# Zeroing, mixer loads, main-step heads and the order of the expert stage in a two-layer diffusion step, rearranged

## The diff under test

It has five parts.

1. In layer 0's projection ScalarE no longer zeroes the whole of y_table after base_x and base_y; only the nine chunk places that may stay unused (4.6 of 12.8 MB) are zeroed, after the last silu of the projection.
2. SP's list in the mixer: after_pair is split into load_after and store_after. In the front steps the load of the next unit stands right behind front_out(s+1) and ahead of base_load(s+1), of the bt, bl and qk loads, of the scatter and the x and y loads; in the main steps it stands ahead of the scatters and of qk_load, and bl_load ahead of x_load. base_load(3) gets a wait for the first group of inverses.
3. The head of each mixer main step: the statistics, exponentials and normalising of the pair before move from the end of the previous step to the head, the next scores move between T1 and XX of level 1, and the turn of that pair from behind T1 to behind XX and YY of level 0. The first direction's product with the state (ks) moves ahead of T1L.
4. In the tail, one packed number per expert (8 times its first chunk plus the number of chunks less one) is made in place of two.
5. In the experts each engine reads that one register instead of three. TensorE's chunk is: second half of gate, all turning of the next tokens, up, first half of the next chunk's gate with the turning of hid after its second and third q, down. x_hi and x_lo are made in halves, and the order of ScalarE's and VectorE's lists follows: ScalarE splits piece 0 between warm-up and Silu, VectorE copies y after piece 3 in place of piece 2. The semaphores that release the weight buffers follow the new order.

```diff
-                    dst = A.y_table.rearrange("(p c) n -> p (c n)", p=P).rearrange("p (m n) -> p m n", n=ZERO)
-                    act.dma_start(dst, G.zero[:, :].unsqueeze(1).to_broadcast([P, MAXC * D // ZERO, ZERO])).then_inc(G.y_zero, 16)
...
                 load_ln_exp(act)
+                if l == 0:
+                    spare = A.y_table[NE * P:MAXC * P, :].rearrange("(p c) n -> p (c n)", p=P).rearrange("p (m n) -> p m n", n=ZERO)
+                    act.dma_start(spare, G.zero[:, :].unsqueeze(1).to_broadcast([P, (MAXC - NE) * D // ZERO, ZERO])).then_inc(G.y_zero, 16)
                 act.wait_ge(s_["silu_done"], CT)
...
-    def after_pair(self, sp, n):
+    def load_after(self, sp, n):
 
         if 1 <= n < len(self.todo):
             sp.wait_ge(self.done, n)
             self.load(sp, n)
+
+    def store_after(self, sp, n):
+
         if 2 <= n < len(self.todo) + 2:
             sp.wait_ge(self.ready, n - 1)
             self.store(sp, n - 2)
...
                 def base_load(s):
                     sp.wait_ge(s_["bt_out"], 32 * (s + 1))
+                    if s == 3:
+                        sp.wait_ge(s_["inv_done"], 1)
...
                 for s in range(FRONT):
                     qk_store(s)
+                    if s + 1 < FRONT:
+                        front_out(s + 1)
+                    units.load_after(sp, s)
+                    if s + 1 < FRONT:
+                        base_load(s + 1)
...
                 for s in range(NT):
                     m = FRONT + PER * s
+                    units.load_after(sp, m)
                     if s < 2:
                         scatter(2 * s + 1)
                         scatter(2 * s + 2)
-                    units.after_pair(sp, m)
+                    units.store_after(sp, m)
                     if s + 1 < NT:
                         bt_load(s + 1)
+                        bl_load(s + 1)
                         x_load(s + 1)
-                        bl_load(s + 1)
                         y_load(s + 1)
-                    units.after_pair(sp, m + 1)
+                    units.load_after(sp, m + 1)
+                    units.store_after(sp, m + 1)
...
+                    units.load_after(sp, m + 2)
                     if s + 1 < NT:
                         qk_load(s + 1)
-                    units.after_pair(sp, m + 2)
+                    units.store_after(sp, m + 2)
...
-                        if v == 0:
-                            turn(m - 1)
+                        if v == 1:
+                            next_scores(m)
                         for d in range(2):
...
                         if v == 0:
-                            next_scores(m)
+                            turn(m - 1)
+                    if s == 0:
+                        pe.wait_ge(s_["s_zero"], 1)
+                    if s == 1:
+                        pe.wait_ge(s_["s_in"], 16)
+                    pe.wait_ge(s_["x_done"], lev(s, LV - 1, 0))
...
-                exps(FRONT - 1)
...
                         if v == 0:
+                            exps(m - 1)
                             take(m - 1)
...
-                    exps(m + 2)
+                exps(PAIRN - 1)
                 take(PAIRN - 1)
...
-                stats(FRONT - 1)
-                norm(FRONT - 1)
 
                 for s in range(NT):
                     tt, st, m = tiles(s), 0 if s == 0 else 1, FRONT + PER * s
                     sc = lambda a, d: col(a[:, d, tt[d], :])
+                    stats(m - 1)
...
                         if v == 0:
+                            norm(m - 1)
                             stats(m)
...
-                    stats(m + 2)
-                    norm(m + 2)
+                stats(PAIRN - 1)
+                norm(PAIRN - 1)
...
-                ch.link(dve.tensor_scalar(R.chunks[:, :], tmp2[:, 0, :], 1.0 / P, None, ALU.mult))
+                ch.link(dve.scalar_tensor_tensor(out=R.pack[:, :], in0=tmp2[:, 0, :], scalar=1.0 / P, in1=base8[:, :],
+                                                 op0=ALU.mult, op1=ALU.add))
...
-                n = eng.value_load(R.chunks[0:1, bass.ds(e, 1)], min_val=1, max_val=NT)
-                base = eng.value_load(R.base[0:1, bass.ds(e, 1)], min_val=0, max_val=MAXC - 1)
-                with eng.If(n > 1):
+                pack = eng.value_load(R.pack[0:1, bass.ds(e, 1)], min_val=0, max_val=8 * MAXC - 1)
+                more, base = pack & 7, pack >> 3
+                with eng.If(more > 0):
                     with eng.Fori(0, NT - 1) as c:
-                        with eng.If(n > c + 1):
+                        with eng.If(more > c):
                             chunk(e, nc.s_assert_within(base + c, 0, MAXC - 1), False, final)
-                chunk(e, eng.value_load(R.last[0:1, bass.ds(e, 1)], min_val=0, max_val=MAXC - 1), True, final)
+                chunk(e, nc.s_assert_within(base + more, 0, MAXC - 1), True, final)
...
+                def gate_head(e, k, between):
+
+                    pe.wait_ge(x_lo_done, k * 2 + 1)
+                    pe.wait_ge(w_lo_done, e * PIECES + 1)
+                    for q in range(4):
+                        mm = gate(q)
+                        if q in between:
+                            between[q]()
+                    mm.then_inc(g_half, 1)
...
-                    pe.wait_ge(x_lo_done, k + 1)
+                    pe.wait_ge(x_lo_done, k * 2 + 2)
+                    pe.wait_ge(w_lo_done, e * PIECES + 2)
+                    for q in range(4, KD):
+                        mm = gate(q)
+                    mm.then_inc(g_p, 1)
+                    turn(k + 1)
                     pe.wait_ge(hid_done, k * 2 + 1)
-                    for n, done in ((0, g_p), (1, u_p)):
-                        for q in range(KD):
-                            j = 2 * n + q // 4
-                            if q % 4 == 0:
-                                pe.wait_ge(w_lo_done, e * PIECES + (j + 1))
-                            at = slice(q * P, (q + 1) * P)
-                            mm = product(G.ps[:, n, :], x_hi[:, at], x_lo[:, at], j, q % 4 * FF, q == 0, q == KD - 1)
-                            if last and q == 3:
-                                mm.then_inc(half_used, 1)
-                        mm.then_inc(done, 1)
-                    turn(k + 1, 0, 4)
-                    hid_turn(k, 0)
-                    turn(k + 1, 4, 6)
-                    hid_turn(k, 1)
-                    turn(k + 1, 6, KD)
-                    pe.wait_ge(ya, k + 1)
-                    pe.wait_ge(yd, k + 1)
+                    for q in range(KD):
+                        if q % 4 == 0:
+                            pe.wait_ge(w_lo_done, e * PIECES + (3 + q // 4))
+                        mm = up(q)
+                        if q % 4 == 3:
+                            mm.then_inc((u_half, u_p)[q // 4], 1)
+                    if last and final:
+                        hid_turn(k, 0)
+                        hid_turn(k, 1)
+                    else:
+                        pe.wait_ge(sg_done, k + 1)
+                        gate_head(e + 1 if last else e, k + 1, {1: lambda: hid_turn(k, 0), 2: lambda: hid_turn(k, 1)})
+                    pe.wait_ge(y_done, k + 1)
+                    pe.wait_ge(y_low, k + 1)
...
                     act.activation(warm[:, :], G.eps[:, :], ACT.Silu)
+                    next_hi(0)
                     act.wait_ge(g_p, k + 1)
                     act.wait_ge(hid_done, k * 2 + 1)
                     act.activation(sg[:, :], G.ps[:, 0, :], ACT.Silu).then_inc(sg_done, 1)
-                    for j in range(3):
-                        next_hi(j)
-                    act.wait_ge(y_p, k * 2 + 1)
+                    if not (last and final):
+                        act.wait_ge(xt_p, k + 3)
+                        act.wait_ge(u_half, k + 1)
+                        take(0)
+                    next_hi(1)
+                    if not (last and final):
+                        act.wait_ge(u_p, k + 2)
+                        take(1)
+                    act.wait_ge(y_p, k + 1)
                     for m in range(2):
                         act.wait_ge(ht_p, k * 2 + (m + 2))
                         act.activation(h_hi[:, m * HQ * P:(m + 1) * HQ * P], hid_turned(m), ACT.Copy).then_inc(h_hi_done, 1)
-                    take(k + 1)
-                    next_hi(3)
+                        next_hi(2 + m)
                     next_hi(4)
-                    act.wait_ge(y_p, k * 2 + 3)
+                    act.wait_ge(y_p, k + 2)
                     act.wait_ge(y_out, k * 16 + 16)
-                    act.activation(y[:, 0:512], G.ps[:, 5, :], ACT.Copy).then_inc(ya, 1)
+                    act.activation(y[:, 0:512], G.ps[:, 5, :], ACT.Copy).then_inc(y_done, 1)
                     next_hi(5)
-                    act.wait_ge(ya, k + 2)
-                    act.wait_ge(yd, k + 2)
+                    act.wait_ge(y_done, k + 2)
+                    act.wait_ge(y_low, k + 2)
...
```

(14 more changed lines are left out.)

93 lines of the change are left out of this document (43 added, 50 removed).

## The computation

```python
def reference(x_prompt, x_sample, cache_k, cache_v, state_dn, c, c_ctx, w_ada, b_ada, ...):
    for l in range(DEPTH):                                   # 2 layers
        sh1, sc1, gt1, sh2, sc2, gt2 = modulation(cond_ctx, w_ada[l], b_ada[l])
        mix, k_c, v_c, s_c = context_mixer(adaln(xp, norm_attn[l], sh1, sc1), *mix_w)
        xp = residual(xp, gt1, mix)
        xp = residual(xp, gt2, routed_moe(adaln(xp, norm_ffn[l], sh2, sc2), *moe_w))
        ...                                                  # the same for the latent tokens xs
    return (xp, xs, new_k, new_v, new_state)

def gated_delta_chunked(q, k, v, g, beta, s0):
    ...
    sol = lax.linalg.triangular_solve(a_mat + jnp.eye(CHUNK), rhs, left_side=True, lower=True, unit_diagonal=True)
    ...
    def step(S, xs):
        u = u0_c - jnp.einsum('bhck,bhkv->bhcv', w_c, S)
        o = jnp.einsum('bhck,bhkv->bhcv', qd_c, S) + jnp.einsum('bhij,bhjv->bhiv', qk_c, u)
        S = S * gt_c[..., None, None] + jnp.einsum('bhck,bhcv->bhkv', kd_c, u)
        return S, o

def routed_moe(h, router_w, router_bias, w_gate, w_up, w_down):
    ...                                                      # top group, top 2 experts, tokens sorted by expert
    hid = jax.nn.silu(lax.ragged_dot(xs, w_gate, sizes)) * lax.ragged_dot(xs, w_up, sizes)
    y = lax.ragged_dot(hid, w_down, sizes)
```

## The kernel as it stood

| | us |
| --- | --- |
| median of three runs (lowest, highest) | 1961.67 (1961.62, 1964.65) |
| the profiled execution | 1962.44 |
| its span, first to last instruction | 1960.7 |

### One profiled run, no edit

The page is one execution under the profiler, slowest core; times in us unless marked ns, Lnnn a source line. Parts: engine busy times, 40 slices in busy tenths (PEclk is TensorE's granted clock), DMA queues, the critical chain, the costliest instruction groups (busy, mean ns, idle before and its releaser), DMA issues. The chain is left out here.

```text
span 1960.7 us, 33800 instructions
## 1 busy us (share of the span) xinstructions
PE 1669.8 (85%) x12165; PEld 1362.4 (69%) x12166; DVE 1223.3 (62%) x1709; ACT 933.2 (48%) x1419; POOL 214.1 (11%) x373
## 2 busy tenths in 40 slices
PE   3979986898895999999949988778879869999992
PEld 0878775787653788888838886767765558888882
DVE  1449543555545986986664972445654478988674
ACT  2234632233322886886544454223332258888651
POOL 0000026111000000000020000631110000000002
PEclk7989998999897999999969999889989979999996
DMA  8295047762304997997553111874113279999764
GB/s 328 75 329 183 1 124 227 222 194 79 117 22 172 370 404 303 368 401 273 225 204 118 44 46 42 223 206 110 45 55 122 96 287 404 395 399 405 304 214 172
DMA packets 198646, 407.14 MB, mean 208 GB/s; under 512 B 89771, under 2 KB 118467, under 8 KB 172935
## 3 DMA queue, kind: packets, MB, share of 16 engines
q1 hardware_dynamic: 164462, 329.26, 47.0%
q10 hardware_dynamic: 25576, 45.40, 6.1%
q0 software_dynamic: 8496, 30.94, 4.3%
HBM read 347.78 MB, written 57.77 MB: 207 GB/s over the span
## 5 line engine op out<-in xcount | busy, mean ns | idle before, releaser
L2288 DVE TENSOR_TENSOR expert_w_lo<-shared,expert_w_hi 128x2048 fp32r<-128x2048 f32 x192 | 430.6, 2284 | 49.2 <-ACT expert_w_hi L2230 47.9
L2230 ACT ACTIVATE expert_w_hi<-shared 128x2048 fp32r<-128x2048 f32 x192 | 359.9, 1910 | 43.6 <-PEq L146 40.7
L2172 PE MATMUL ps<-expert_w_hi,expert_x_hi 128*128 128x512 f32 x592 | 232.9, 393 | 6.6 <-DVE expert_x_lo L2284 6.6
L2174 PE MATMUL ps<-expert_w_hi,expert_x_lo 128*128 128x512 f32 x592 | 232.5, 393 | 0.0
L2173 PE MATMUL ps<-expert_w_lo,expert_x_hi 128*128 128x512 f32 x592 | 232.4, 393 | 0.0
L2172 PEld LDWEIGHTS ps<-expert_w_hi,expert_x_hi 128*128 128x128 f32 x592 | 112.5, 190 | 30.9 <-issue 7.4
L2174 PEld LDWEIGHTS ps<-expert_w_hi,expert_x_lo 128*128 128x128 f32 x592 | 112.4, 190 | 23.6
L2173 PEld LDWEIGHTS ps<-expert_w_lo,expert_x_hi 128*128 128x128 f32 x592 | 112.6, 190 | 23.4
L2208 PE MATMUL ps<-expert_w_hi,expert_hid_hi 128*128 128x512 f32 x296 | 118.5, 400 | 1.0 <-ACT expert_hid_hi L2262 0.5
L2209 PE MATMUL ps<-expert_w_lo,expert_hid_hi 128*128 128x512 f32 x296 | 115.5, 390 | 0.0
L627 PE MATMUL ps<-projection_hT_hi,kvrows_r 128*128 128x256 f32 (+1 forms) x384 | 90.5, 317 | 21.6 <-DVE shared_r L534 21.6
(11 more groups left out here) (374 smaller groups left out, 3438.4 us busy)
## 6 DMA issues: line engine op xcount, KB each, us to landing
shared<-in_w_up SPq DMA_DIRECT2D x64, 1024.0 KB, 8.6
shared<-in_w_down SPq DMA_DIRECT2D x64, 1024.0 KB, 10.5
shared<-in_w_gate SPq DMA_DIRECT2D x64, 1024.0 KB, 6.9
qkv<-in_w_ada SPq DMA_DIRECT2D x20, 1280.0 KB, 6.1
shared<-in_w_in SPq DMA_DIRECT2D x10, 2048.0 KB, 9.4
y_table<-expert_y ACTq DMA_DIRECT2D x37, 512.0 KB
qkvT<-in_w_ada SPq DMA_DIRECT2D x20, 768.0 KB, 8.7
y_table<-zero ACTq DMA_DIRECT2D x1, 12800.0 KB, 54.8
```

What stands on the lines that cost most here:

```text
L2172: pe.matmul(bank, hi, w_hi[:, j, w], start=first, stop=False)
L2174: return pe.matmul(bank, lo, w_hi[:, j, w], start=False, stop=last)
L2230: act.activation(w_hi[:, j, :], raw[:, j, :], ACT.Copy).then_inc(w_hi_done, 1)
L2288: dve.tensor_tensor(w_lo[:, j, :], raw[:, j, :], w_hi[:, j, :].bitcast(F32), ALU.subtract).then_inc(w_lo_done, 1)
```

## A guess before measuring

TensorE was taken to bound the expert stages and to wait in mixer and projection. Zeroing -7.7, front -24, main steps -16 and experts -8 make -55.7, from 1962.4 to 1907 us; own range 1893 to 1921, full range 1888 to 1940.

## On the chip

Run time went down by 1.5%.

| | us |
| --- | --- |
| before, median (lowest, highest) | 1961.95 (1961.62, 1964.65) |
| changed, median (lowest, highest) | 1933.62 (1930.68, 1935.11) |
| ratio, 95% interval | 0.9851 (0.9834 to 0.9868) |
| profiled execution of the changed kernel, its span | 1930.68, 1928.9 |

What follows compares the result with a forecast made beforehand.

Steps and rivals of the forecast that it cites:

- Zeroing: Layer 0's projection: TensorE's 13.2 us wait at L627 becomes about 5.5, -7.7 us; the late smaller zeroing costs 0 to +2.8.
- The front: Mixer steps before the main steps: unit loads issued earlier, -10.5 us in layer 0 and -13.5 in layer 1.
- I take 2.2 us per layer: Mixer front: shorter waits for unit loads keep TensorE's clock up, worth 2.2 us per layer.
- I cost it at nothing: Mixer front: base_load(s+1), inverses, scatters, X(0), Y(0) and qk behind the unit load cost 0; first main step up to 5 us late.
- The unit-loaded main steps: Mixer: three of five main steps per layer are held by unit loads and were given little gain.
- The heads: Mixer main steps: second level 3.5 us earlier, 2 if the clock falls; -6 us in layer 0, -10 in layer 1.
- The experts: Expert stage: chunk period falls from 18.39 to 18.1 us, set by a loop over ScalarE and VectorE; 37 chunks, -8 us.
- the disputed term: Expert chunk start on ScalarE, store of y to table load: 2.69 us shrinks by 1.0; ends -25 and +26 us for the stage.
- the third: Mixer: unit loads push small loads out, first main steps start late, half of 40 us is lost, 1927 us; chance 0.09.
- The first rival: Experts: transfers set the period, which stays at 18.39 us whatever the engines do, 1915 us; chance 0.19.
- The second: Experts: ScalarE's chunk start shrinks by 0.5 us or nothing, loop 18.6 to 19.1 us, 1923 to 1941; chance 0.14.
- The fourth: Experts: Copy and Silu share no table, two more loads per chunk, +96, 2010 us; 0.08 including a mixture of other rivals.

Runs made afterwards that it cites:

- the part alone: The kernel before with only the zeroing changed (nine chunk places zeroed at the projection's end instead of the whole table at its middle): 1957.19 us, ratio 0.9963.
- the scatters' swap: The changed kernel with SP issuing the two scatters ahead of the unit load in main steps 0 and 1, as before the change: 1914.25 us, ratio 0.9758.

## Looking back

### Why the prediction was right or wrong

**Zeroing, right.** -7.7 was forecast, -8.9 came in the profile, and 0.9963 of the whole (7.3 us) from the part alone. The wait at L627 went from 13.2 to 5.5 as worked out; the late issue took 0.57 us, where 2.8 was the other end, and was on no path that the rows show.

**The front: the direction right, both sizes too large, -11.7 up to the first T1 instead of -24.** By the lateness of the loads 8.25 and 11.55 us were to go (with 2.2 the latter makes 13.75, not the 13.5 of the sum); TensorE's waits for units 1 to 4 went from 14.2 to 6.7 and from 19.1 to 9.3, that is by 7.5 and 9.8. This looks closer than it is: 1.7 and 3.3 of it are unit 4's wait in main step 0, whose load had not been late (0.06 and 0.07), so that inside the fronts the waits for units fell by 5.8 and 6.5. What is missing is in "the two of 0.06 and 0.07, where nothing stands between": in layer 0 front_out(s+1), with three transfers, still stands between, and two loads are issued 1.66 and 2.54 us after the bias products (282.36 to 284.02, 307.73 to 310.27); in layer 1 it is 0.21 and 0.63. The step that failed is the next one, "I take 2.2 us per layer" for a clock that stays up: the granted clock in layer 0's front is 0.87, it was 0.88, and in layer 1's 0.87 after 0.83. In layer 0 the products of unit 1 still take 3.6 us behind a wait of 3.4, and those of unit 3 as long: the clock is at 0.50 there since the new wait of 4.1 us at the turn, which comes from the late qk store. The qk store is among what the forecast put behind the load ("I cost it at nothing"); for the time that was right, since with the store on ScalarE's queue the fronts became no shorter (on top of the scatters' swap). The runs show that the place behind front_out is no oversight: with the load ahead of it the fronts became 5 us longer, since base_load waits for front_out's write in the same in-order list.

**The unit-loaded main steps, wrong in sign.** "Three of them are held by unit loads, so that I give them little" was forecast; steps 0 and 1 of layer 0 and step 0 of layer 1 became 13 us longer, although 7 us of waiting for units of before (1.7, 2.1 and 3.3) went out of them. The forecast priced what the load was moved past in the front, and not the eight scatter issues it was moved past in main steps 0 and 1. These had lain in SP's idle time beside its wait for the products; now they lie between two loads. Three new waits (5.2 and 2.7 us in layer 0, 4.4 in layer 1) and the products after them, at half clock, 3.5 to 3.6 instead of 1.95 us each, are 17 us. The one swap gave back 19 us in these three steps and 19 us of the median (1933.6 to 1914.3); the other main steps of its profile were 4.4 us longer. The waits that went and came do not add up to the 13 us: by them and the products behind them the three steps should be some 7 us longer, and the other 6 no row explains. Layer 0's mixer varied by 5 us between two profiles of one kernel.

**The heads, right.** -3.5 in a step without unit loads was forecast, -3.0 to -4.8 came (heads put back), through the two rows that were named: a wait of 2.25 us instead of 3.73 at the turn, and XX and YY of level 0 at full clock ahead of it. Together they are worth 15.5 to 22 us, by the medians and by the profiles. So the -5.6 us of all main steps are -19.4 in the six steps that wait for no unit any more, +0.5 in step 2 of layer 0 and +13.2 in the other three. By layer they are +3.3 and -9.0, where the forecast had -6 and -10. Layer 1 came close by two things that cancel: its four steps that wait for no unit gained 13.7 (the forecast counted three steps per layer as held by unit loads, but units reach only into its first two), and its step 0 lost 4.7.

**The experts, right.** The loop was worked out at 18.1 us, 18.2 came; -8 was forecast, -7.6 came. (From 18.39 to 18.1 would have been -0.29 per chunk and -11 us; the forecast took -0.22 and gives no reason.) The start of a chunk, which the forecast called the disputed term, is the register loads': two of them are 0.9 us per chunk, and 34 us of the total. It went from 2.69 to 1.77 us, by 0.9 where 1.0 was taken; the idle part is 0.34 and not the 1.1 that was to show it, because ScalarE's split fills the rest. With all three loads the period was to be 19.1 and the stage 26 us longer; 19.15 and 26 came in the run with three loads, so the loop itself is borne out at two points. The rule of the Trainium skill that was weighed ("ScalarE: Activation LUTs", "What ACT_TABLE_LOAD costs", 1.38 us of drain at a switch to a different set) would have left the period at 18.6. The table load starts 0.34 us after the end of ScalarE's last split, so no such drain stands ahead of it here; the trace does not tell whether this load, the only one in the loop, switches the set. The load's own 1.28 us agree.

**The sum.** -7.7 -24 -16 -8 were forecast, -8.9, -11.7 up to the first T1, -5.6 in the main steps, -7.6, and +2 in tails and combine came, which is -31.8. Of the rivals, the third named the loss of half the mixer's gain and gave 1927; its mechanism (X, Y and the inverses' inputs late) isn't what was seen, it was the next unit load that came late. The first rival, a period set by the transfers, fell: the period is 18.2 us at 402 GB/s and a DMA share still 1.00, in those eight chunks neither TensorE, ScalarE nor VectorE waits for a weight piece, and SP stands waiting 118.8 of 145.7 us for a free buffer. The second fell with the start of 1.77 us. The fourth was not seen: no table load stands between the split of piece 0 and the Silu.

1933.6 us lies in the range of 1888 to 1940, but not in the forecast's own 1893 to 1921, and half of the gain is missing. The range was that wide for the start of a chunk, which came as forecast. What missed is the mixer, by 12 us in the front and 10 in the main steps, where 5 were allowed. That the range held this is luck, and so is that the time falls into the second rival's 1923 to 1941.

### What to carry to other kernels

When a transfer is moved forward in a queue that is worked off in order, list what it was moved past in every loop, and ask of each whether it had been issued in time that the queue spent waiting anyway: there it was free, and behind the moved one it is not. A wait for a write, standing in the same list, caps how far a large load can go ahead of that write. A stage that is close to its bound by the busiest engine is best forecast by closing the loop over the other engines with the durations of the rows, and register loads between two iterations belong into that loop. Here the loop's new order without the saved loads would have been a loss.

### What the runs showed of the hardware that I had not expected

Two more register loads per expert on each engine cost 0.9 us per chunk, though ScalarE's last split ended 0.34 us before the table load when there was one (idle 1.65 with three). They are not counted as busy, and appear only as idle time "issue" before the next instruction.

TensorE's granted clock held at 1.00 through a wait of 2.25 us at a head in the changed kernel (eight turns in 1.09 us), and it was 0.50 after one of 3.73 before the change. With waits of 2.9 us at the last head the same step took 38.2 us in one execution and 41.0 in another. Nor is the last wait alone enough to tell: in layer 0's changed front the products of unit 3 ran at 0.50 behind a wait of only 1.7 us, with the clock down since the 4.1 us at the turn before them.

The scatters' small transfers took up to 3.5 us each to issue behind a 2 MB load (this one was the third behind it), where others of the same form took 0.49; the first one behind the load took 0.49 too:

```profile
337.10 3.50 SPq L1193 DMA_DIRECT2D base_x<-mixer_Rt  x1
```

Why is not settled by these runs; only that SP's list stands still meanwhile.
